# Splitting the norm-and-transpose step into chunks and placing the chunks of the next group between matmuls, in a decoder layer on eight cores

## The chip, the cores and the metric

The kernel runs on the 8 cores of one Trainium2 chip. The batch of 16 sequences is split over the cores, two to a core (NBC = 2), and no core talks to another. The metric is the device time in microseconds (us) of the slowest core. PE is TensorE (matmuls), PEld its weight loads, ACT is ScalarE, DVE is VectorE, POOL is GpSimd and SP is SyncE, which here only issues DMA.

## The reference

One decoder layer, cut to what matters here. Only the last two blocks (gates and output, MLP) are touched by the change.

```python
h = rms_norm(x, ln_mix_pre)                       # (B, 2048, 1024)
proj = h @ w_in                                   # q, kv, rotary key, stick-breaking qkv, memory q, gate logits
o_mla, o_sb, o_mem = ...                          # three attention branches, 512 columns each
gates = sigmoid(gate_logits + b_gate)             # (B, S, 3, 1024)
merged = sum(gates[:, :, i] * (o_i @ w_branch_out[i]) for i in range(3))
y = merged @ w_out
x = x + rms_norm(y, ln_mix_post)
h = rms_norm(x, ln_mlp_pre)
u = relu(h @ w_mlp_up) ** 2                       # 4096 columns
x = x + rms_norm(u @ w_mlp_down, ln_mlp_post)
```

## The kernel before

The program has four blocks, each ended by a barrier of all engines (`P.flush`): phase A for the first sequence, phase A for the second (projections and the three attentions, results to a scratch tensor `oscr` in HBM), phase C (gates, branch outputs, output projection, for both sequences) and phase D (the MLP, for both). Every instruction goes through helpers (`MM`, `TR`, `ACT`, `TS`, `TT`, `STT`) that append it to the list of its engine and note what it reads and writes; each engine runs its list strictly in the order in which Python wrote it, and semaphores stand in for the dependencies. So the order of the Python calls is the order on each engine.

`norm_transpose` takes tokens in rows, normalises them and leaves them transposed in bf16, as the matmuls need them. It has a first half on ACT and DVE (per tile of 128 tokens one `Square` with a running sum, then one `Ln` and one `Exp` for all tiles, then one scaling per tile on DVE into `hn`) and a second half of four steps `kp`, each with transposes on PE into PSUM bank 6 or 7 and two evictions with the gain, one on DVE and one on ACT. It is written out in one piece wherever it is called.

Phase C has 8 groups of 512 tokens. In group n it issues the loads of group n+1 first (`issue_loads`: `og`, the attention results, then `xr`, the rows of x; both have two buffers). The `xr` buffer of group n+1 is the one from which group n-1 is stored, so SP waits for that store's landing before it issues the load. Then it runs `norm_transpose` of group n into the one buffer `hTc`, then eight steps `e`. One step has three rounds `i`: 8 gate matmuls (`wg`), a `Sigmoid` on ACT (`t_gt`), 4 branch matmuls (`wbr`), a product on DVE; POOL sums the three. A round takes two of six PSUM banks that rotate, so a step takes all six once. At the end of the group come 64 matmuls with `wout`, four tiles `tb` of 16, each followed by `Square`, `Ln`, `Exp` on ACT, two `STT` on DVE (`t_tt`) and one add on POOL, and then the store from `xr` (`out<-t_xr`).

Phase D has 16 units of 256 tokens. The weights `wup` and `wdn` stay in SBUF. A unit has 32 steps f: `up(f)` is 8 matmuls of 256 columns into one of two banks, a `Relu` on ACT (`t_rl`) and a square on DVE (`t_uT`); `down(f)` is 4 matmuls of 512 columns into four banks that collect over the unit. `down(f-2)` is issued after `up(f)`. The load of unit n+1 (`t_x<-out`) is issued at the start of unit n, again after the landing of the store of unit n-1. At f = 20, between `up(20)` and `down(18)`, stands the whole `norm_transpose` of unit n+1 into the other one of two buffers `h2T`. After `down(31)` come `Square` (four), `Ln`, `Exp`, `STT` (`t_ttd`) and the adds on POOL of the unit's end, and the first `Relu` of the next unit stands behind them on ACT.

Of the kernel before, what the change touches and what calls it, by code (L numbers as in the profile page):

```python
# [8 lines left out]
BF16 = mybir.dt.bfloat16  # L9
I32 = mybir.dt.int32  # L10
AF = mybir.ActivationFunctionType
ALU = mybir.AluOpType
# [4 lines left out]
D = 1024  # L17
TG = 512
NG = S // TG
EPS = 1e-6  # L20
# [179 lines left out]
def TR(P, out, in_, ident, rd, wr):  # L200
    P.op("pe", lambda e: e.transpose(out=out, in_=in_, identity=ident), rd, wr)  # L201


def ACT(P, out, in_, func, rd, wr, **kw):
    P.op("act", lambda e: e.activation(out=out, in_=in_, func=func, **kw), rd, wr)  # L205


def TS(P, eng, out, in0, s1, op0, rd, wr, s2=None, op1=None):
    if op1 is None:
        P.op(eng, lambda e: e.tensor_scalar(out=out, in0=in0, scalar1=s1, scalar2=None, op0=op0), rd, wr)  # L210
    else:
        P.op(eng, lambda e: e.tensor_scalar(out=out, in0=in0, scalar1=s1, scalar2=s2, op0=op0, op1=op1), rd, wr)
# [66 lines left out]
                issue(j + depth)  # L279


def norm_transpose(P, env, tiles, gcol0, dst, dst_res, stage, tb_groups):
    ntb = len(tiles)
    junk, ss, lnv, rstd, hn = stage["junk"], stage["ss"], stage["lnv"], stage["rstd"], stage["hn"]
    for grp in tb_groups:
        a, bnd = grp[0], grp[-1] + 1
        for tb in grp:
            xa, xr = tiles[tb]
            ACT(P, junk.h[:], xa, AF.Square, [xr], [junk.r(), ss.r(tb)], accum_out=ss.h[:, tb:tb + 1])
        ACT(P, lnv.h[:, a:bnd], ss.h[:, a:bnd], AF.Ln, [ss.r(t) for t in grp], [lnv.r(t) for t in grp],  # L290
            scale=1.0 / D, bias=EPS)
        ACT(P, rstd.h[:, a:bnd], lnv.h[:, a:bnd], AF.Exp, [lnv.r(t) for t in grp], [rstd.r(t) for t in grp],
            scale=-0.5)
        for tb in grp:
            xa, xr = tiles[tb]
            TS(P, "dve", hn.h[:, tb, :], xa, rstd.h[:, tb:tb + 1], ALU.mult, [xr, rstd.r(tb)], [hn.r(tb)])
    for kp in range(4):
        bank = env.pst[:, kp % 2, :]
        bres = env.tbank[kp % 2]
        for kk in range(2):  # L300
            k = 2 * kp + kk
            for tb in range(ntb):
                TR(P, bank[:, kk * 512 + tb * 128: kk * 512 + (tb + 1) * 128], hn.h[:, tb, k * 128:(k + 1) * 128],
                   env.ident, [hn.r(tb), env.cres], [bres])
        for kk in range(2):
            k = 2 * kp + kk
            src = bank[:, kk * 512: kk * 512 + ntb * 128]
            g = env.cols[:, gcol0 + k: gcol0 + k + 1]
            if kk == 0:
                TS(P, "dve", dst[:, k, 0:ntb * 128], src, g, ALU.mult, [bres, env.cres], [dst_res])  # L310
            else:
                ACT(P, dst[:, k, 0:ntb * 128], src, AF.Copy, [bres, env.cres], [dst_res], scale=g)


def rstd_from_psum(P, env, bank_ap, bank_res, n_feat, tmp, out, cols):
# [509 lines left out]
def phase_C(P, nc, sc, env, x_d, O_d, wg_d, wb_d, wout_d, gpost_d, out_d, sbuf):  # L825
# [8 lines left out]
    xr = [sbuf(sc, "xr%d" % i, [128, 4, 1024], F32) for i in range(2)]  # L834
# [2 lines left out]
    stage = dict(junk=sbuf(sc, "junkc", [128, 1024], BF16), ss=sbuf(sc, "ssc", [128, 4], F32),  # L837
                 lnv=sbuf(sc, "lnvc", [128, 4], F32), rstd=sbuf(sc, "rstdc", [128, 4], F32),
                 hn=sbuf(sc, "hnc", [128, 4, 1024], BF16))
    hT = sbuf(sc, "hTc", [128, 8, TG], BF16)  # L840
    merged = sbuf(sc, "merged", [128, 8, TG], BF16)
    gt = [[sbuf(sc, "gt%d_%d" % (r, i), [128, TG], F32) for i in range(3)] for r in range(2)]
    ssy = sbuf(sc, "ssy", [128, 4], F32)
# [19 lines left out]
    def issue_loads(n):  # L863
        b, g = groups[n]
        t0 = g * TG
        P.dma("sp", og[n % 2].h[:], O_d[b, :, :, t0:t0 + TG].rearrange("c p t -> p c t"), og_slot[n % 2],
              writes=[og[n % 2].r()])
        P.dma("sp", xr[n % 2].h[:], x_d[b, t0:t0 + TG, :].rearrange("(t p) d -> p t d", p=128), xr_slot[n % 2],
              writes=[xr[n % 2].r(t) for t in range(4)])

    issue_loads(0)
    for n, (b, g) in enumerate(groups):
        t0 = g * TG
        if n + 1 < len(groups):
            issue_loads(n + 1)
        xb = xr[n % 2]
        ogb = og[n % 2]
        norm_transpose(P, env, [(xb.h[:, t, :], xb.r(t)) for t in range(4)], C_GPRE, hT.h, hT.r(), stage,
                       [[0, 1, 2, 3]])
        for e in range(8):  # L880
            gts = gt[e % 2]
            for i in range(3):
                bk, br = banks.get()
                c = i * 8 + e
                for k in range(8):
                    MM(P, bk, wg.h[:, e * 3 + i, k, :], hT.h[:, k, :], k == 0, k == 7, [wg.r(e), hT.r()], [br])
                ACT(P, gts[i].h[:], bk, AF.Sigmoid, [br, env.cres], [gts[i].r()], bias=cols[:, C_BG + c:C_BG + c + 1])
                bk2, br2 = banks.get()
                for k in range(4):
                    MM(P, bk2, wb.h[:, e * 3 + i, k, :], ogb.h[:, i * 4 + k, :], k == 0, k == 3, [wb.r(e), ogb.r()], [br2])  # L890
                TT(P, "dve", gts[i].h[:], bk2, gts[i].h[:], ALU.mult, [br2, gts[i].r()], [gts[i].r()])
            TT(P, "pool", gts[0].h[:], gts[0].h[:], gts[1].h[:], ALU.add, [gts[0].r(), gts[1].r()], [gts[0].r()])
            TT(P, "pool", merged.h[:, e, :], gts[0].h[:], gts[2].h[:], ALU.add, [gts[0].r(), gts[2].r()], [merged.r()])
        for tb in range(4):
            yb, (yr0, yr1) = ybanks.get()
            for half in range(2):
                for k in range(8):
                    MM(P, yb[:, half, :], merged.h[:, k, tb * 128:(tb + 1) * 128], wout.h[:, k, half * 512:(half + 1) * 512],
                       k == 0, k == 7, [merged.r(), wout.r()], [yr0 if half == 0 else yr1])
            ACT(P, stage["junk"].h[:].rearrange("p (a b) -> p a b", a=2), yb, AF.Square, [yr0, yr1], [stage["junk"].r(), ssy.r(tb)],  # L900
                accum_out=ssy.h[:, tb:tb + 1])
            ACT(P, lny.h[:, tb:tb + 1], ssy.h[:, tb:tb + 1], AF.Ln, [ssy.r(tb)], [lny.r(tb)], scale=1.0 / D, bias=EPS)
            ACT(P, rsy.h[:, tb:tb + 1], lny.h[:, tb:tb + 1], AF.Exp, [lny.r(tb)], [rsy.r(tb)], scale=-0.5)
            t_ = tt[tb % 2]
            for half in range(2):
                STT(P, t_.h[:, half * 512:(half + 1) * 512], yb[:, half, :], rsy.h[:, tb:tb + 1],
                    gbc.h[:, half * 512:(half + 1) * 512], ALU.mult, ALU.mult,
                    [yr0 if half == 0 else yr1, rsy.r(tb), gbc.r()], [t_.r()])
            TT(P, "pool", xb.h[:, tb, :], xb.h[:, tb, :], t_.h[:], ALU.add, [xb.r(tb), t_.r()], [xb.r(tb)])
        P.dma("sp", out_d[b, t0:t0 + TG, :].rearrange("(t p) d -> p t d", p=128), xb.h[:], st_slot[n % 2],  # L910
              reads=[xb.r(t) for t in range(4)])


def phase_D(P, nc, sd, env, wup_d, wdn_d, gpost_d, out_d, sbuf):
# [10 lines left out]
                 hn=sbuf(sd, "hnd", [128, 2, 1024], BF16))  # L925
    h2T = [sbuf(sd, "h2T%d" % i, [128, 8, UT], BF16) for i in range(2)]
    rl = [sbuf(sd, "rl%d" % i, [128, UT], BF16) for i in range(3)]
    uT = [sbuf(sd, "uT%d" % i, [128, UT], BF16) for i in range(4)]
    ssz = sbuf(sd, "ssz", [128, 4], F32)
    ssz2 = sbuf(sd, "ssz2", [128, 2], F32)  # L930
    lnz = sbuf(sd, "lnz", [128, 2], F32)
# [19 lines left out]

    def prep(n):
        xb_ = x1[n % 2]
        norm_transpose(P, env, [(xb_.h[:, t, :], xb_.r(t)) for t in range(2)], C_GMLP, h2T[n % 2].h, h2T[n % 2].r(),
                       stage, [[0, 1]])

    DEPTH = 2
    issue_load(0)
    prep(0)
    for n, (b, u) in enumerate(units):  # L960
        t0 = u * UT
        if n + 1 < len(units):
# [4 lines left out]
        def up(f):  # L967
            ub, ur = ubanks.get()
            for k in range(8):
                MM(P, ub[:, 0:UT], wup.h[:, k, f * 128:(f + 1) * 128], hcur.h[:, k, :], k == 0, k == 7,  # L970
                   [wup.r(f // 4), hcur.r()], [ur])
            r_ = rl[f % 3]
            u_ = uT[f % 4]
            ACT(P, r_.h[:], ub[:, 0:UT], AF.Relu, [ur], [r_.r()])
            TT(P, "dve", u_.h[:], r_.h[:], r_.h[:], ALU.mult, [r_.r()], [u_.r()])

        def down(f):
            u_ = uT[f % 4]
            for tb in range(2):
                for half in range(2):  # L980
                    zb, zr = zbank[tb * 2 + half]
                    MM(P, zb, u_.h[:, tb * 128:(tb + 1) * 128], wdn.h[:, f, half * 512:(half + 1) * 512], f == 0, f == 31,
                       [u_.r(), wdn.r(f // 4)], [zr])

        for f in range(32 + DEPTH):
            if f < 32:
                up(f)
            if f == 20 and n + 1 < len(units):
                prep(n + 1)
            if f - DEPTH >= 0:  # L990
                down(f - DEPTH)
        for tb in range(2):
# [119 lines left out]
```

How the kernel before makes its waits and increments, by code:

```python
    def _emit_stream(self, eng, e):  # L119
        waited = self.waited[eng]
        for o in self.streams[eng]:
            best = {}
            for d in o.deps:
                if d.is_dma:
                    key, sem, val = ("s", id(d.slot)), d.slot.sem, d.val
                else:
                    key, sem, val = ("e", d.eng), self.esem[d.eng], d.val
                if val > best.get(key, (None, 0))[1]:
                    best[key] = (sem, val)
            for key, (sem, val) in best.items():
                if waited.get(key, 0) >= val:
                    continue
                waited[key] = val
                e.wait_ge(sem, val)
            inst = o.fn(e)
            if o.is_dma:
                inst.then_inc(o.slot.sem, 16)
            elif o.needs_inc:
                inst.then_inc(self.esem[eng], 1)
            o.done = True
        for x in ("pe", "act", "dve", "pool"):
            if x != eng and waited.get(("e", x), 0) < self.count[x]:
                waited[("e", x)] = self.count[x]
                e.wait_ge(self.esem[x], self.count[x])
        for sl in self.slots:
            key = ("s", id(sl))
            if sl.count and waited.get(key, 0) < 16 * sl.count:
                waited[key] = 16 * sl.count
                e.wait_ge(sl.sem, 16 * sl.count)
```

## Time and profile before

| what | us |
|---|---|
| median of 2 timed runs (4539.53 and 4549.43) | 4544.48 |
| the profiled execution | 4246.24 |
| its span on the slowest core (core 3) | 4244.7 |
| spans of the eight cores | 4204.2 to 4244.7 |
| phases A, both sequences | to about 2222 |
| phase C | about 2222 to 3045 |
| phase D | about 3045 to 4244.7 |

Times in the rows are us from the start of the span of core 3. A row of the timeline has start, length, engine, line, operation, output and inputs, shape and count; in brackets stands how long the engine had been idle and what ended that. A matmul's length holds its way through the array, so the distance between two starts is the better measure of its cost.

### The profile page before, as it was taken

What the parts mean: (1) busy time and instruction counts of PE and PEld (TensorE: products, weight loads), DVE (VectorE), ACT (ScalarE), POOL (GpSimd) and SP (SyncE); (2) the same over time, 40 slices, a digit from 0 to 9 for tenths busy, and PEclk for the clock granted to TensorE, in tenths of its full rate; (3) what the DMA queues carried; (4) which work ended last, traced back from release to release, by engine and by line L of the source; (5) the groups of instructions that cost most, each with busy time, mean ns of one, the idle gap of its engine ahead of it and who ended that gap; (6) DMA issues with size and microseconds to landing.
All of it is one profiled execution on the core that took longest, in us unless ns stands there. A gap on an engine that the chain in (4) does not pass through costs nothing. (4 is left out here: it accounts for less than half of the span.)

```text
span 4244.7 us, 53166 instructions; the slowest of 8 cores (4204.2 to 4244.7 us)
## 1 busy us (share of the span) xinstructions
PE 3179.7 (75%) x16232; PEld 1489.9 (35%) x16232; DVE 1199.3 (28%) x1886; ACT 1974.1 (47%) x3434; POOL 510.8 (12%) x498
## 2 busy tenths in 40 slices
PE   4767676877475767777766887888568888888887
PEld 2222221312122222122122333333245555555555
DVE  2242423422324243242231222222212222222222
ACT  2428478499434574966972333333212222222222
POOL 1010100100110000010012233223300000000000
PEclk8778898989786878989897998899889999999998
DMA  5230310300331203021008111210381010101010
GB/s 100 47 70 19 62 28 18 60 6 6 77 65 40 53 22 71 1 50 33 1 23 171 55 55 63 86 70 21 69 134 41 21 41 21 41 21 41 21 41 21
DMA packets 98208, 199.76 MB, mean 47 GB/s; under 512 B 5392, under 2 KB 41360, under 8 KB 97936
## 3 DMA queue, kind: packets, MB, share of 16 engines
q0 software_dynamic: 48928, 82.03, 12.3%
q1 hardware_dynamic: 49008, 114.33, 7.9%
q8 instruction: 143, 2.34, 0.2%
q14 instruction: 129, 1.06, 0.1%
HBM read 232.22 MB, written 46.14 MB: 66 GB/s over the span
## 5 line engine op out<-in xcount | busy, mean ns | idle before, releaser
L205 ACT ACTIVATE t_scrA<-ps 128x512 bf16<-128x512 f32 (+5 forms) x1024 | 623.4, 651 | 128.0 <-PE ps L197 118.0
L197 PE MATMUL ps<-t_h2T,t_wup 128*128 128x256 bf16 x4096 | 556.8, 282 | 73.9 <-ACT t_rl L205 43.6
L197 PE MATMUL ps<-t_wdn,t_uT 128*128 128x512 bf16 x2048 | 549.8, 395 | 7.3 <-DVE t_uT L216 6.9
L205 ACT ACTIVATE t_rl<-ps 128x256 bf16<-128x256 f32 x512 | 195.0, 384 | 731.1 <-PE ps L197 730.0
L197 PEld LDWEIGHTS ps<-t_h2T,t_wup 128*128 128x128 bf16 x4096 | 412.8, 101 | 248.6 <-issue 97.4
L216 DVE TENSOR_TENSOR t_uT<-t_rl 128x256 bf16<-128x256 bf16 x512 | 177.2, 350 | 747.8 <-PE ps L197 606.5
L197 PE MATMUL ps<-t_hTc,t_wg 128*128 128x512 bf16 x1536 | 376.1, 389 | 13.9 <-ACT t_hTc L205 13.9
L197 PE MATMUL ps<-t_scrA,t_vaug 128*128 128x512 bf16 (+3 forms) x640 | 248.1, 388 | 171.7 <-ACT t_scrA L205 167.5
L197 PE MATMUL ps<-t_hT,ws_wch 128*128 128x512 bf16 (+1 forms) x1216 | 296.4, 397 | 90.7 <-DMA ws_wch<-w 55.0
L216 DVE TENSOR_TENSOR t_lsum<-t_lsum,t_scrA 128x1024 bf16<-128x1024 bf16 (+3 forms) x288 | 173.5, 602 | 500.2 <-ACT t_scrA L205 444.7
L197 PE MATMUL ps<-t_scrA,t_cmat 128*128 128x512 bf16 (+2 forms) x704 | 219.4, 399 | 126.3 <-ACT t_scrA L205 124.8
L205 ACT ACTIVATE t_ef<-ps 128x1024 f32<-128x1024 f32 (+3 forms) x352 | 303.3, 862 | 10.6 <-PE ps L197 10.4
L205 ACT ACTIVATE t_scrA<-t_ef 128x1024 bf16<-128x1024 f32 (+2 forms) x320 | 295.0, 922 | 0.7
L205 ACT ACTIVATE t_gt<-ps,t_cols 128x512 f32<-128x512 f32 x192 | 132.2, 689 | 343.8 <-PE ps L197 343.7
L197 PEld LDWEIGHTS ps<-t_wdn,t_uT 128*128 128x128 bf16 x2048 | 205.6, 101 | 164.7 <-issue 32.8
L228 DVE RECIPROCAL t_rec<-ps 64x512 f32<-64x512 f32 x64 | 214.9, 3358 | 139.8 <-PE ps L197 129.6
L216 DVE TENSOR_TENSOR t_gt<-ps,t_gt 128x512 f32<-128x512 f32 x192 | 132.8, 692 | 397.0 <-PE ps L197 379.8
L197 PE MATMUL ps<-t_qaug,t_kaug 128*128 128x512 bf16 (+3 forms) x640 | 244.5, 394 | 0.0
L197 PEld LDWEIGHTS ps<-t_hTc,t_wg 128*128 128x128 bf16 x1536 | 152.6, 100 | 204.4 <-issue 32.0
L197 PEld LDWEIGHTS ps<-t_hT,ws_wch 128*128 128x128 bf16 x1216 | 118.8, 103 | 259.7 <-issue 153.3
L216 POOL TENSOR_TENSOR t_x<-t_x,t_ttd 128x1024 f32<-128x1024 f32 x32 | 76.5, 2391 | 1098.2 <-DVE t_ssz L216 1096.2
L197 PE MATMUL ps<-t_og,t_wbr 128*128 128x512 bf16 x768 | 201.0, 385 | 0.0
(123 smaller groups left out, 3134.8 us busy)
## 6 DMA issues: line engine op xcount, KB each, us to landing
ws_wch<-w POOLq DMA_DIRECT2D x144, 256.0 KB, 4.7
t_xs<-x SPq DMA_DIRECT2D x32, 512.0 KB, 5.0
t_xr<-x SPq DMA_DIRECT2D x8, 2048.0 KB, 10.9
out<-t_xr SPq DMA_DIRECT2D x8, 2048.0 KB, 7.6
t_x<-out SPq DMA_DIRECT2D x16, 1024.0 KB, 4.9
out<-t_x SPq DMA_DIRECT2D x16, 1024.0 KB, 4.0
t_og<-oscr SPq DMA_DIRECT2D x8, 1536.0 KB, 12.7
t_scrA<-w1v POOLq DMA_DIRECT2D x8, 1024.0 KB, 9.8
```

The lines of the kernel that those rows point to most:

```text
L197: P.op("pe", lambda e: e.matmul(out, lhsT, rhs, start=start, stop=stop, skip_group_check=skip), rd, wr)
L205: P.op("act", lambda e: e.activation(out=out, in_=in_, func=func, **kw), rd, wr)
L216: P.op(eng, lambda e: e.tensor_tensor(out=out, in0=in0, in1=in1, op=op), rd, wr)
L228: P.op("dve", lambda e: e.reciprocal(out=out, in_=in_), rd, wr)
```

## The change

`norm_transpose` becomes `norm_transpose_chunks`, which returns five functions: the first half (statistics and scaling), and the four steps `kp`. A new `norm_transpose` calls them in a row, and phase A goes on using it. In phase C `hTc` gets a second buffer, group 0 is prepared ahead of the loop, and in group n the five chunks of group n+1 are issued ahead of steps e = 1, 3, 4, 5 and 6. In phase D the five chunks of unit n+1 are issued behind `up(f)` for f = 8, 18, 21, 24 and 27 in place of all at f = 20; `down(f-6)` takes the place of `down(f-2)`, and `uT` has eight buffers in place of four.

```diff
-def norm_transpose(P, env, tiles, gcol0, dst, dst_res, stage, tb_groups):
+def norm_transpose_chunks(P, env, tiles, gcol0, dst, dst_res, stage, tb_groups):
...
+    def stats():
+        for grp in tb_groups:
...
+            for tb in grp:
+                xa, xr = tiles[tb]
+                TS(P, "dve", hn.h[:, tb, :], xa, rstd.h[:, tb:tb + 1], ALU.mult, [xr, rstd.r(tb)], [hn.r(tb)])
+
+    chunks = [stats]
     for kp in range(4):
...
+        def tr(kp=kp):
+            bank = env.pst[:, kp % 2, :]
...
+        chunks.append(tr)
+    return chunks
+
+
+def norm_transpose(P, env, tiles, gcol0, dst, dst_res, stage, tb_groups):
+    for ch in norm_transpose_chunks(P, env, tiles, gcol0, dst, dst_res, stage, tb_groups):
+        ch()
...
-    hT = sbuf(sc, "hTc", [128, 8, TG], BF16)
+    hTs = [sbuf(sc, "hTc%d" % i, [128, 8, TG], BF16) for i in range(2)]
...
+    def prep(n):
+        xb_ = xr[n % 2]
+        return norm_transpose_chunks(P, env, [(xb_.h[:, t, :], xb_.r(t)) for t in range(4)], C_GPRE, hTs[n % 2].h,
+                                     hTs[n % 2].r(), stage, [[0, 1, 2, 3]])
+
     issue_loads(0)
+    for ch in prep(0):
+        ch()
     for n, (b, g) in enumerate(groups):
...
-        norm_transpose(P, env, [(xb.h[:, t, :], xb.r(t)) for t in range(4)], C_GPRE, hT.h, hT.r(), stage,
-                       [[0, 1, 2, 3]])
+        hT = hTs[n % 2]
+        pchunks = prep(n + 1) if n + 1 < len(groups) else []
         for e in range(8):
+            if pchunks and e in (1, 3, 4, 5, 6):
+                pchunks[{1: 0, 3: 1, 4: 2, 5: 3, 6: 4}[e]]()
...
-    uT = [sbuf(sd, "uT%d" % i, [128, UT], BF16) for i in range(4)]
+    uT = [sbuf(sd, "uT%d" % i, [128, UT], BF16) for i in range(8)]
...
-    DEPTH = 2
+    DEPTH = 6
+    NU = DEPTH + 2
     issue_load(0)
-    prep(0)
+    for ch in prep(0):
+        ch()
...
+        pchunks = prep(n + 1) if n + 1 < len(units) else []
+        sched = {8: 0, 18: 1, 21: 2, 24: 3, 27: 4}
         for f in range(32 + DEPTH):
             if f < 32:
                 up(f)
-            if f == 20 and n + 1 < len(units):
-                prep(n + 1)
+            if f in sched and pchunks:
+                pchunks[sched[f]]()
             if f - DEPTH >= 0:
                 down(f - DEPTH)
```

## Rows read from the trace of the kernel before

**Rows 1.** Core 3 by stretches: us, busy us (count) of each engine, granted PE clock, DMA

```profile
2562.00:2568.00 6.00, 5.95 (x16) 2.19 (x17) 0.16 (x1) 1.97 (x2) 0.00 (x0) 0.56 1.05 400
2568.00:2629.00 61.00, 58.96 (x274) 26.52 (x271) 16.44 (x24) 15.84 (x23) 20.01 (x16) 1.00 0.01 2
3601.00:3613.00 12.00, 9.12 (x48) 5.48 (x47) 5.72 (x10) 4.42 (x16) 4.81 (x2) 0.72 0.19 75
```

**Rows 2.** Timeline of phase C, from the output matmuls of a group to the next gates

```profile
2629.48 13.97 PE L197 MATMUL ps<-t_wout,t_merged 128*128 128x512 bf16 x64 [2.52 <-POOL t_merged L216]
2634.39 1.28 ACT L205 ACT_TABLE_LOAD   x1
2635.68 0.20 ACT L205 ACTIVATE t_lny<-t_ssy 128x1 f32<-128x1 f32 x1
...
2645.17 1.04 ACT L205 ACTIVATE t_junkc<-t_xr 128x1024 bf16<-128x1024 f32 x1
2645.43 1.60 DVE L220 SCALAR_TENSOR_TENSOR t_tt<-ps,t_rsy,t_gbc 128x512 f32<-128x512 f32 x2 [1.85 <-ACT t_rsy L205]
2650.42 0.21 ACT L205 ACTIVATE t_rstdc<-t_lnvc 128x4 f32<-128x4 f32 x1
2653.59 1.31 PEld L201 LDWEIGHTS ps<-t_cmat,t_hnc 128*128 128x128 bf16 x13 [0.56 <-issue]
2657.31 0.37 SPq L117 DMA_DIRECT2D t_xr<-x  x1
2659.95 3.33 PE L197 MATMUL ps<-t_hTc,t_wg 128*128 128x512 bf16 x8 [1.74 <-ACT t_hTc L205]
```

**Rows 3.** DMA issues of 2656 to 2659 us, of 2226 to 2260, and of the whole page

```profile
t_xr<-x SPq DMA_DIRECT2D x1, 2048.0 KB, 11.0
t_xr<-x SPq DMA_DIRECT2D x1, 2048.0 KB, 58.7
t_x<-out SPq DMA_DIRECT2D x16, 1024.0 KB, 4.9
```

**Rows 4.** Timeline, PE and SP, of phase C's group 0

```profile
2227.61 28.82 SPq L117 DMA_DIRECT2D t_xr<-x  x1
2269.66 3.57 PE L197 MATMUL ps<-t_hTc,t_wg 128*128 128x512 bf16 x8 [1.74 <-ACT t_hTc L205]
2279.45 1.89 PE L197 MATMUL ps<-t_hTc,t_wg 128*128 128x512 bf16 x8
2287.22 1.89 PE L197 MATMUL ps<-t_hTc,t_wg 128*128 128x512 bf16 x8
```

**Rows 5.** Timeline of phase D around f = 20

```profile
3568.43 1.04 PE L197 MATMUL ps<-t_h2T,t_wup 128*128 128x256 bf16 x8
3569.95 1.05 ACT L205 ACTIVATE t_junkd<-t_x 128x1024 bf16<-128x1024 f32 x1
3572.72 0.20 ACT L205 ACTIVATE t_rstdd<-t_lnvd 128x2 f32<-128x2 f32 x1
3574.56 0.67 PEld L201 LDWEIGHTS ps<-t_cmat,t_hnd 128*128 128x128 bf16 x7 [0.57 <-issue]
3577.65 1.91 PE L197 MATMUL ps<-t_wdn,t_uT 128*128 128x512 bf16 x4
3581.07 1.04 PE L197 MATMUL ps<-t_wdn,t_uT 128*128 128x512 bf16 x4
```

**Rows 6.** Timeline of phase D, one unit's end and the next one's start

```profile
3601.04 1.91 PE L197 MATMUL ps<-t_h2T,t_wup 128*128 128x256 bf16 x16
3605.83 1.86 PE L197 MATMUL ps<-t_h2T,t_wup 128*128 128x256 bf16 x8 [2.88 <-ACT t_rl L205]
3609.95 0.38 SPq L117 DMA_DIRECT2D out<-t_x  x1
3612.25 1.04 PE L197 MATMUL ps<-t_h2T,t_wup 128*128 128x256 bf16 x8
3614.33 0.37 SPq L117 DMA_DIRECT2D t_x<-out  x1
```

More of the change, by code:

```diff
@@ L279, in run @@
                 issue(j + depth)
-def norm_transpose(P, env, tiles, gcol0, dst, dst_res, stage, tb_groups):
+def norm_transpose_chunks(P, env, tiles, gcol0, dst, dst_res, stage, tb_groups):
     ntb = len(tiles)
     junk, ss, lnv, rstd, hn = stage["junk"], stage["ss"], stage["lnv"], stage["rstd"], stage["hn"]
[L285 to L296, printed above, removed]
-    for kp in range(4):
[L298 to L312, printed above, removed]
@@ new lines, in stats @@
+    def stats():
+        for grp in tb_groups:
+            a, bnd = grp[0], grp[-1] + 1
+            for tb in grp:
+                xa, xr = tiles[tb]
+                ACT(P, junk.h[:], xa, AF.Square, [xr], [junk.r(), ss.r(tb)], accum_out=ss.h[:, tb:tb + 1])
+            ACT(P, lnv.h[:, a:bnd], ss.h[:, a:bnd], AF.Ln, [ss.r(t) for t in grp], [lnv.r(t) for t in grp],
+                scale=1.0 / D, bias=EPS)
+            ACT(P, rstd.h[:, a:bnd], lnv.h[:, a:bnd], AF.Exp, [lnv.r(t) for t in grp], [rstd.r(t) for t in grp],
+                scale=-0.5)
+            for tb in grp:
+                xa, xr = tiles[tb]
+                TS(P, "dve", hn.h[:, tb, :], xa, rstd.h[:, tb:tb + 1], ALU.mult, [xr, rstd.r(tb)], [hn.r(tb)])
@@ new lines, in norm_transpose_chunks @@
+    chunks = [stats]
+    for kp in range(4):
+        def tr(kp=kp):
+            bank = env.pst[:, kp % 2, :]
+            bres = env.tbank[kp % 2]
+            for kk in range(2):
+                k = 2 * kp + kk
+                for tb in range(ntb):
+                    TR(P, bank[:, kk * 512 + tb * 128: kk * 512 + (tb + 1) * 128], hn.h[:, tb, k * 128:(k + 1) * 128],
+                       env.ident, [hn.r(tb), env.cres], [bres])
+            for kk in range(2):
+                k = 2 * kp + kk
+                src = bank[:, kk * 512: kk * 512 + ntb * 128]
+                g = env.cols[:, gcol0 + k: gcol0 + k + 1]
+                if kk == 0:
+                    TS(P, "dve", dst[:, k, 0:ntb * 128], src, g, ALU.mult, [bres, env.cres], [dst_res])
+                else:
+                    ACT(P, dst[:, k, 0:ntb * 128], src, AF.Copy, [bres, env.cres], [dst_res], scale=g)
+        chunks.append(tr)
@@ L953, in prep @@
         xb_ = x1[n % 2]
-        norm_transpose(P, env, [(xb_.h[:, t, :], xb_.r(t)) for t in range(2)], C_GMLP, h2T[n % 2].h, h2T[n % 2].r(),
-                       stage, [[0, 1]])
-    DEPTH = 2
+        return norm_transpose_chunks(P, env, [(xb_.h[:, t, :], xb_.r(t)) for t in range(2)], C_GMLP, h2T[n % 2].h,
+                                     h2T[n % 2].r(), stage, [[0, 1]])
+    DEPTH = 6
+    NU = DEPTH + 2
     issue_load(0)
-    prep(0)
+    for ch in prep(0):
+        ch()
     for n, (b, u) in enumerate(units):
@@ L972, in up @@
             r_ = rl[f % 3]
-            u_ = uT[f % 4]
+            u_ = uT[f % NU]
             ACT(P, r_.h[:], ub[:, 0:UT], AF.Relu, [ur], [r_.r()])
@@ L977, in down @@
         def down(f):
-            u_ = uT[f % 4]
+            u_ = uT[f % NU]
             for tb in range(2):
```

## The prediction

> **What bounds the kernel now.** I read the spans of the cores first (4204 to 4245 us, so no core or die stands out and core 3 may speak for all), then the chain of waits and the windows, and then the timeline of one group of phase C and one unit of phase D. Nothing of phase A changes: its calls come in the old order. In both later phases TensorE is the bound as long as it is fed. In phase C the steps e run with hardly a gap and at granted clock 1.00, the 2.4 GHz level [rows 1]; one step takes 2287.22 - 2279.45 = 7.77 us [rows 4]. In phase D the reader should take from the timeline a beat of 0.87 us for every `up` and every `down` (the two pieces from 3577.65 to 3581.07 in rows 5 take 3.42 at the low clock, which is twice that).
>
> Two kinds of gap break this. In phase C, TensorE has done with a group at 2629.48 + 13.97 = 2643.45 and begins the next gates at 2659.95, 16.5 us later [rows 2]: statistics, scaling, transposes, evictions in series. After it the clock is at 0.56 for a while [rows 1], that is mostly at 1.2 GHz; steps 0 of group 0 took 9.79 against 7.77, a loss of 2.0 us [rows 4]. In phase D `up(20)` starts at 3568.43, `down(18)` could follow at 3569.30 and starts at 3577.65: 8.35 us, and the low clock adds 3.42 - 1.74 = 1.7 [rows 5]. The other gap of a unit is at its start: `up(2)` waits until 3605.83 for the `Relu` of `up(0)`, which stands on ScalarE behind the statistics of the unit before [rows 6].
>
> **What the change takes away.** Seven gaps of 16.5 + 2.0 = 18.5 us in phase C (130 us) and fifteen of 10.05 us in phase D (151 us), together 281 us, 6.6% of the execution. This is the price of the old order, not yet the gain.
>
> **What it adds on TensorE.** The transposes no longer hide in a gap. Thirteen weight loads of them take 1.31 us [rows 2], 0.10 each, so 32 cost 3.2 us in a group; seven take 0.67 in phase D [rows 5], so 16 cost 1.5 us in a unit. Their evictions are 0.35 to 0.69 us on engines that are idle most of the time [rows 1], and they have banks 6 and 7 to themselves; I cost them at nothing, because ScalarE and VectorE have some 5 us free in each step e and over 1 us in each f. Without that cover it would be up to 8 x 0.7 us in a group.
>
> **What it adds as a wait: phase C.** The first chunk now stands on ScalarE ahead of the sigmoids of step 1. Its `Square` reads the `xr` of the next group, and that load is issued only when the store of the group before has landed: at 2657.31, 13.9 us after the end T of the output matmuls [rows 2], and it lands 11.0 us later [rows 3], at T + 24.9. Before, this same load had a whole group of time; now it is wanted about 8 us after T. Behind the waiting `Square` all sigmoids are queued, behind these the products on VectorE, and TensorE has six banks, which is step 1 and no more: at T + w + 15.5 it must stop, where w is what it already waited at the group's border. It goes on when the first sigmoid of step 1 is done. From `Square` to the end of `Exp` are 2650.63 - 2645.17 = 5.5 us [rows 2]. `Ln` and `Sigmoid` need different tables, so two table loads come in, each 1.28 long [rows 2], and a sigmoid of 0.69: 5.5 + 2.6 + 0.7 = 8.8, so T + 33.7. Waits together are then w + (33.7 - 15.5 - w) = 18.2 us whatever w is. Against 16.5 that is 1.7 worse, with the transposes 4.9 worse, the loss by the clock as before.
>
> Here a rule bears on the sum. The row shows a table load at 2634.39 of 1.28 us and `Ln` starting at 2635.68, with no pause [rows 2]. The Trainium skill, page ScalarE: Activation LUTs, section What ACT_TABLE_LOAD costs, gives about 2.66 us for a switch, with a drain; by it the two switches would put the restart 2.8 us later. This trace does not show the drain, and I go by the row.
>
> So six groups (1 to 6) lose 4.9 each, 29 us. Group 0 had no gap of this kind inside it: its load of group 1 is issued at 2227.61 and takes 58.7 us [rows 3, 4], to 2286.3, so sigmoids come at 2295.1, while TensorE wants its bank at 2287.22 [rows 4]; 8 us, with 3.2 for transposes and 2.0 for the clock 13 us. Group 7 prepares nothing and loses its gap of 18.5; in its place stands at most the eviction of the last output tile, to 2645.43 + 1.60 = T + 3.6 [rows 2]: 15 us gained. Phase C: 29 + 13 - 15 = 27 us slower. Its bounds: with the load 1.5 us earlier and no 2.0 for the clock 27 - 9 - 14 = 4, with 2 us of low clock at each border more, 41.
>
> **Phase D.** Count from the start of a unit's first `up`, 3601.04. The load of the next unit is issued at +13.3, here 4.38 us behind the store's issue [rows 6]; over the 14 such pairs of SP's timeline the distance is 4.07 to 6.24, mean 4.54, so +13.45, and it takes 4.9 [rows 3]: +18.35. The chunk of f = 8 is reached earlier. `up(2)` starts at +4.8 [rows 6]. With depth 6, seven `up` and two `down` follow to the end of `up(8)`, 9 x 0.87 = 7.8 us, and some 2.5 for the low clock (four pieces from 3605.83 to 3612.25 took 6.42 in place of 3.5 [rows 6], the granted clock there being 0.72 [rows 1]): +15.1. ScalarE then stands at the `Square` until +18.35, works until 3572.92 - 3569.95 = 3.0 later [rows 5], and the `Relu` of `up(9)` is done at +21.8. TensorE has two banks: it gets through `down(2)`, `up(9)`, `down(3)`, `up(10)`, `down(4)` and stops at +19.4. A wait of 2.4 us, between nothing and 4.1 (the largest distance), and behind it between nothing and 1.7 us of low clock as in rows 5; I take 1.0, since the shorter gap in rows 6 brought a low clock as well. A unit gains 10.05 - 1.5 - 2.4 - 1.0 = 5.15 us. Unit 0 doesn't wait for the load, but has four `down` more to do behind its last weights, 3.5 us: about the same. Phase D: 15 x 5.15 = 77 us faster; bounds 15 x 2.75 = 41 and 15 x 8.55 = 128.
>
> Depth 6 itself is worth nothing that I can find: `down(0)` was not what waited at the start of a unit, `up(2)` was, for a `Relu` that keeps its place on ScalarE. What it does is keep `down` supplied during the wait at f = 8.
>
> **The sum.** 4246 + 27 - 77 = 4196 us for an execution like the profiled one, 1.2% less. The timed runs are 298 us longer than the profiled execution, and no row says where. If that lies in TensorE's streaming (298 of 3180 us busy, 9%), then waits that a DMA or ScalarE ends grow shorter by as much as TensorE arrives later: 0.09 x 15.5 = 1.4 us in 7 groups, 0.09 x 14.6 = 1.3 us in 14 units, 28 us. With this the forecast is 4544 + 27 - 77 - 28 = 4466 us, 1.7% faster. Without it, 4494.
>
> **Rivals.**
> 1. The load in phase D comes in time: the wait and the low clock behind it vanish, 14 x 3.4 less the 18 already taken, 30 us: 4436. For it: only 2.4 us are missing. Against: rows 6. Chance 0.17.
> 2. Neither load is waited for, as the plan of the change has it: phase C then keeps 130 - 22 for transposes - 15 at the borders = 93, phase D 128: 4323. Against it stands the place of the store in SP's queue. Chance 0.04.
> 3. The waits are dearer than I have them: 41 us lost in C, 41 gained in D, so 4544: the stall is moved, not hidden. This is the change not doing what it says. For it: in C the border gap comes back in step 2 almost to the microsecond. Chance 0.19.
> 4. Slower: the denser stream of C and D is granted less clock. Its place is the streaming of C and D, 8 x 76 + 16 x 55.5 = 1500 us, by the beats above. It turns the gain into a loss from 78/1500 = 5% on; at twice that, 150 us, the time is 4616. For it: the timed runs are 7% over the profiled one, which some such loss could be. Against: the dense stretches of steps e stand at 1.00 [rows 1]. The Trainium skill, page TensorE: Matmul & The Clock Gate, section Part 1: The HAM clock gate, has a limiter that slows a whole die once three of its cores run dense matmuls; all eight do so here, and this trace doesn't show it. Chance 0.04.
>
> **How the numbers follow.** Forecast 0.56, its own range 4430 to 4500 as the clock losses and the 28 us fall. A measurement of this kernel can tell about 2%, 91 us. Below 4453 lie rivals 1 and 2 nearly whole and a quarter of the forecast: 0.35. Above 4635 lies the far end of rival 4, which I round up to 0.03. The rest, 0.62, is within 2%. The range, 4400 to 4550, leaves out rival 2, rival 4 and the outer ends.
>
> **What the changed kernel's profile would show.** In phase C: no transposes between groups, a pause of TensorE of some 15 us ahead of step 2 in groups 1 to 6, ended by ScalarE, whose first `Square` waits for the `xr` load; four table loads in a group; a group period near 102 us (the stores were about 97.5 apart). In phase D: no gap at f = 20, a gap of 2 to 3 us ahead of `up(11)`, the start of a unit as before, units 5 us shorter. The forecast is wrong if that load lands otherwise than 14 + 11 us after T, if the low clock appears where I have none, or if a granted clock below 1.00 shows inside dense stretches.

## The result, and the profile after

The changed kernel took 4255.35 us (median of 11 runs, 4192.72 to 4433.75), the kernel before 4242.59 (median of 10, 4236.43 to 4549.43). The ratio is 0.9918, with a 95% interval of 0.9891 to 0.9945: 0.8% faster; it leaves out runs in which a die was granted a lower clock and took longer, about half of the changed kernel's, and by their times the two behind the 4544.48 us as well. Seven of the ten runs of the kernel before took 4236 to 4254 us, as its profiled execution did (4246.24). The profiled execution of the changed kernel took 4197.98 us.

Where did the time go? Both traces have a load at the head of phase C and one at the head of phase D that mark the phases. First before, then after (timeline of SP: start, length, what).

```profile
2221.98 0.34 SPq L117 DMA_DIRECT2D t_gbc<-gpost  x1
3049.75 0.35 SPq L117 DMA_DIRECT2D t_gbd<-gpost  x1
```

```profile
span 4196.4 us, 52729 instructions; the slowest of 8 cores (4156.6 to 4196.4 us)
...
2209.57 0.34 SPq L117 DMA_DIRECT2D t_gbc<-gpost  x1
3065.38 0.35 SPq L117 DMA_DIRECT2D t_gbd<-gpost  x1
```

Phase C went from 827.8 to 855.8 us, 28.0 longer. Phase D went from 4244.7 - 3049.75 = 1194.9 to 4196.4 - 3065.38 = 1131.0 us, 63.9 shorter. Together that is -36 us, 0.85% of 4240. (Phases A, where nothing changed, differ by 12 us between these two executions, each told from its own slowest core; so I compare phases and not spans.)

How far does the slowest core speak for the others? The same two rows, read on all eight cores, give for phase C 818.7 to 827.8 us before (median 824.8) and 828.8 to 855.8 after (median 839.3): longer on every core, but by 14.5 us in the median and by 28.0 on the slowest. Phase D has medians of 1195.3 and 1130.8, so there the 64 us hold for all.

**Phase C.** The timeline of group 3 of the changed kernel, from the last output matmuls of the group before to the restart of TensorE; in brackets the idle time before and what ended it. Compare it with [rows 2].

```profile
2556.85 1.89 PE L197 MATMUL ps<-t_hTc,t_wg 128*128 128x512 bf16 x8
2563.22 0.38 SPq L117 DMA_DIRECT2D out<-t_xr  x1
2571.52 1.03 PE L197 MATMUL ps<-t_og,t_wbr 128*128 128x512 bf16 x4
2571.64 0.37 SPq L117 DMA_DIRECT2D t_xr<-x  x1
2583.67 1.06 ACT L205 ACTIVATE t_junkc<-t_xr 128x1024 bf16<-128x1024 f32 x1 [18.91 <-DMA t_xr<-x]
...
2588.61 1.28 ACT L205 ACT_TABLE_LOAD   x1
2589.91 0.20 ACT L205 ACTIVATE t_lnvc<-t_ssc 128x4 f32<-128x4 f32 x1
...
2590.43 1.28 ACT L205 ACT_TABLE_LOAD   x1
2590.51 2.74 DVE L210 TENSOR_SCALAR t_hnc<-t_xr,t_rstdc 128x1024 bf16<-128x1024 f32 x4 [24.87 <-ACT t_rstdc L205]
2591.72 1.84 ACT L205 ACTIVATE t_gt<-ps,t_cols 128x512 f32<-128x512 f32 x3
2592.56 3.48 PE L197 MATMUL ps<-t_hTc,t_wg 128*128 128x512 bf16 x8 [20.01 <-ACT t_gt L205]
```

The reader should see that the border is gone (the gates start at 2556.85 right behind the output matmuls) and that the gap stands 15 us later. ScalarE sat idle for 18.91 us with the sigmoids of step 1 queued behind a `Square` whose data had not come; TensorE ran out of banks after step 1 and waited 20.01 us. The load was issued 14.8 us after the border and landed 11.9 later. In groups 1, 2, 4 and 5 the border and the pause share the sum, as in these rows of the same timeline; the first rows also show what a chunk of eight transposes costs TensorE, 2396.69 - 2396.25 = 0.44 us.

```profile
2354.66 1.89 PE L197 MATMUL ps<-t_hTc,t_wg 128*128 128x512 bf16 x8 [2.87 <-DVE t_tt L220]
2386.04 3.57 PE L197 MATMUL ps<-t_hTc,t_wg 128*128 128x512 bf16 x8 [15.67 <-ACT t_gt L205]
...
2396.25 0.61 PE L201 MATMUL ps<-t_cmat,t_hnc 128*128 128x128 bf16 x8
2396.69 1.89 PE L197 MATMUL ps<-t_hTc,t_wg 128*128 128x512 bf16 x8
...
2456.41 1.89 PE L197 MATMUL ps<-t_hTc,t_wg 128*128 128x512 bf16 x8 [0.28 <-DVE t_tt L220]
2487.58 3.57 PE L197 MATMUL ps<-t_hTc,t_wg 128*128 128x512 bf16 x8 [18.05 <-ACT t_gt L205]
```

2.87 + 15.67 = 18.5 and 0.28 + 18.05 = 18.3: what TensorE no longer waits at the border it waits ahead of step 2. On this core the six groups come to 18.3 to 20.0 us. How much it is depends on when the load lands: on six of the cores it mostly took 9.5 us, and border and pause come to 16.8 to 17.1 in the mean of the groups, hardly more than the 16.5 of the old gap. On cores 4 and 5 it took 10.4 to 11.9, and they come to 18.8 and 19.0; these two have the longest phase C (851.6 and 855.8 us) and core 5 sets the time of the kernel. In c_only below the slow loads (10.8 to 12.9 us) are on cores 0 and 1 instead, so they do not belong to a place.

**Phase D.** One unit of the changed kernel, TensorE with the rows of ScalarE and SP that explain it:

```profile
3591.92 1.91 PE L197 MATMUL ps<-t_h2T,t_wup 128*128 128x256 bf16 x16
3596.70 5.82 PE L197 MATMUL ps<-t_h2T,t_wup 128*128 128x256 bf16 x40 [2.87 <-ACT t_rl L205]
3600.82 0.38 SPq L117 DMA_DIRECT2D out<-t_x  x1
3605.20 0.37 SPq L117 DMA_DIRECT2D t_x<-out  x1
3609.30 1.03 PE L197 MATMUL ps<-t_wdn,t_uT 128*128 128x512 bf16 x4
3610.04 1.06 ACT L205 ACTIVATE t_junkd<-t_x 128x1024 bf16<-128x1024 f32 x1 [3.46 <-DMA t_x<-out]
3613.77 1.86 PE L197 MATMUL ps<-t_h2T,t_wup 128*128 128x256 bf16 x8 [3.44 <-ACT t_rl L205]
3628.06 0.39 PE L201 MATMUL ps<-t_cmat,t_hnd 128*128 128x128 bf16 x4
3628.29 1.03 PE L197 MATMUL ps<-t_wdn,t_uT 128*128 128x512 bf16 x4
```

The 8.35 us at f = 20 are gone, and a chunk of four transposes costs 0.23 us (3628.06 to 3628.29). But `up(11)` waits for the `Relu` of `up(9)`, which stands behind the `Square`, which waits for the load. Over the phase the list of waits says it in two rows:

```profile
PE ps L197 <- ACT t_rl L205: 98.2, 29, 5.6
ACT t_junkd L205 <- DMA t_x<-out: 58.1, 14, 5.6
```

Before, the first of them stood at 43.6 us for 15 times; 54.6 us in 14 units are new, 3.9 us each. The clock is seen in the windows (us, busy us and counts, granted clock, DMA):

```profile
3613.00:3617.00 4.00, 3.23 (x15) 1.91 (x16) 2.11 (x5) 1.18 (x4) 0.00 (x0) 0.58 0.02 6
3617.00:3650.00 33.00, 33.00 (x241) 22.70 (x239) 6.39 (x22) 8.74 (x22) 0.00 (x0) 1.00 0.01 1
2596.00:2640.00 44.00, 44.00 (x230) 20.90 (x228) 12.63 (x20) 14.38 (x21) 13.91 (x11) 1.00 0.00 1
```

Behind the new pause the clock is mostly at 1.2 GHz for a few us; the dense stretches of both phases stand at 2.4 GHz as before.

### The profile page after: what moved, and what is told of

Same layout as the page of the kernel before. It is cut to its first block and busy times, and to the rows that moved or that the text cites. A ratio compares the mean times of both kernels' runs of the same rounds, so it can differ in the third digit from the quotient of the medians.

```text
span 4196.4 us, 52729 instructions; the slowest of 8 cores (4156.6 to 4196.4 us)
## 1 busy us (share of the span) xinstructions
PE 3116.3 (74%) x16232; PEld 1467.5 (35%) x16232; DVE 1182.9 (28%) x1886; ACT 1984.6 (47%) x3448; POOL 510.9 (12%) x498
## 5 line engine op out<-in xcount | busy, mean ns | idle before, releaser
L197 PE MATMUL ps<-t_wdn,t_uT 128*128 128x512 bf16 x2048 | 525.6, 388 | 0.0
L205 ACT ACTIVATE t_ef<-ps 128x1024 f32<-128x1024 f32 (+3 forms) x352 | 302.6, 860 | 11.9 <-PE ps L197 11.8
## 6 DMA issues: line engine op xcount, KB each, us to landing
t_xr<-x SPq DMA_DIRECT2D x8, 2048.0 KB, 11.1
t_og<-oscr SPq DMA_DIRECT2D x8, 1536.0 KB, 13.6
```

Of the source, the lines that this page charges most:

```text
L197: P.op("pe", lambda e: e.matmul(out, lhsT, rhs, start=start, stop=stop, skip_group_check=skip), rd, wr)
```

## The experiments

Theory: in both phases the first chunk is issued before the load that it reads can have landed, and every later `Sigmoid` or `Relu` is queued behind it on ScalarE, so TensorE stops when its banks are full. Rivals: the statistics and table loads themselves stop it; or the phases' shares are chance. For each kernel the length of the phase is told from the same two SP rows and the end of the span, and for phase D the mean distance of two stores over ten units, from the third to the thirteenth. All c_ kernels are the change in phase C alone and all d_ kernels the change in phase D alone, each with the edit that is shown; the other phase is that of the kernel before.

| kernel | ratio (95%) | phase C, us | phase D, us | unit of D, us |
|---|---|---|---|---|
| before | 1 | 827.8 | 1194.9 | 70.64 |
| the change | 0.9918 (0.9891 to 0.9945) | 855.8 | 1131.0 | 66.21 |
| c_only | 1.0032 (0.9983 to 1.0082) | 868.4 | | |
| c_late | none | 738.7 | | |
| c_data | 0.9737 (0.9660 to 0.9814) | 729.8 | | |
| d_only | none | | 1135.6 | 65.85 |
| d_only5 | 0.9806 (0.9631 to 0.9980) | | 1133.0 | 66.16 |
| d_late | 0.9688 (0.9659 to 0.9716) | | 1062.6 | 60.91 |
| d_x3 | 0.9815 (0.9782 to 0.9848) | | 1117.2 | 64.80 |
| d_x3early | 0.9639 (0.9523 to 0.9754) | | 1062.0 | 61.05 |
| d_depth2 | 0.9719 (0.9680 to 0.9759) | | 1066.7 | 61.84 |
| d_depth2_late | 0.9636 (0.9461 to 0.9810) | | 1061.8 | 61.51 |
| both_late | 0.9503 (0.9434 to 0.9571) | 739.3 | | |
| combo | 0.9342 (0.9175 to 0.9509) | | | |

Where a ratio is missing, too few runs could be compared. A single trace tells the length of a phase to some 10 us: the change and c_only have the same phase C, and their slowest cores differ by 12.6 us. The ratios of d_only5, d_x3early, d_depth2_late and combo come from one round, in which the runs of the kernel before that count are 4240 to 4245 us and one of 4297.33. That one makes their intervals wide and lifts their base by up to 18 us, so these four may read 0.4% low.

**c_only: phase C of the change with phase D of the kernel before.** No edit beyond that.

> The change in phase C alone, phase D as before. Theory (the first Square of the next group waits for the xr load, and the pause at the group's border comes back ahead of step 2): phase C 27 us longer, some 4268 us against 4241, ratio 1.006 (1.002 to 1.010). Rival (phase C is hidden as planned, and it is phase D that falls short): 93 us less, 4148 us, ratio 0.978.

The ratio is 1.0032, within the range expected, and not below 0.998, so phase C does not gain. On the slowest core the trace has phase C 40.6 us longer than before (the change's own had 28.0), in the median of the cores 13.6 (838.4), with ScalarE waiting 120.5 us for `xr` in seven groups and TensorE 128.1 us for `t_gt`. The rival with 93 us gained is out.

**c_late: the chunks of phase C later.**

```diff
-            if pchunks and e in (1, 3, 4, 5, 6):
-                pchunks[{1: 0, 3: 1, 4: 2, 5: 3, 6: 4}[e]]()
+            if pchunks and e in (4, 5, 6, 7):
+                for ci in {4: (0,), 5: (1,), 6: (2,), 7: (3, 4)}[e]:
+                    pchunks[ci]()
```

> Phase C alone, its five chunks ahead of steps 4, 5, 6 and 7 (two at 7) in place of 1, 3, 4, 5, 6. Theory (only the landing of the load is too late): the load lands 25 us after the border, step 4 comes at 31 us, so no wait for it; ScalarE's own 8.8 us of statistics and table loads against 7.8 us of banks leave a pause of up to 1.4 us a group. Seven groups gain 18.5 - 3.2 - 1.4 - 1.9 = 12 us: 84 us less, 4157 us, ratio 0.980. Rival (the statistics and the two table loads on ScalarE stop TensorE wherever they stand): a pause of 8 us or more stays and the ratio is 0.992 or more.

Phase C took 738.7 us, 89 less than before (84 expected), and the two runs that could be compared took 4151.82 and 4152.48 us (4157 expected). The waits of `t_junkc` for `xr` and of the gates for `t_gt` are no longer in the list. What is left: the transposes at step 5 wait for the scaling, 0.45 us at a time as here.

```profile
2647.67 0.22 PE L201 MATMUL ps<-t_cmat,t_hnc 128*128 128x128 bf16 x1 [0.45 <-DVE t_hnc L210]
2648.33 0.22 PE L201 MATMUL ps<-t_cmat,t_hnc 128*128 128x128 bf16 x1 [0.45 <-DVE t_hnc L210]
```

**c_data: chunks where the change has them, but no load to wait for.** The statistics and the scaling for group n+1 read the rows of group n, so the gates are computed from the wrong group.

```diff
     def prep(n):
-        xb_ = xr[n % 2]
+        xb_ = xr[max(n - 1, 0) % 2]
```

> Phase C alone, chunks at steps 1, 3, 4, 5, 6 as in the change, but the statistics and the scaling for the next group read the rows of the current group, which are in SBUF already (the gates of groups 1 to 7 are thus those of the group before). The same work on every engine, the same table loads, no wait for a load. Theory: as with the late chunks, pause up to 1.4 us, ratio 0.980 (0.977 to 0.984). Rival (ScalarE's work and table loads make the pause): ratio as with the change in phase C alone, about 1.00.

The ratio is 0.9737; its interval holds the expected 0.980 near its upper end, and phase C took 729.8 us, 98 less than before. The work, the order and the four table loads of a group are those of the change; only the wait is gone, and with it the pause. What ScalarE's work costs TensorE at step 1 is the one row that is left, 1.0 us a group:

```profile
PE ps L197 <- ACT t_gt L205: 6.8, 7, 1.0
```

So the pause is the load's, and the table loads are not what makes it.

**d_only and d_only5: phase D of the change with phase C of the kernel before.** One kernel, run twice.

> The change in phase D alone, phase C as before. Theory: 64 us less, as the two traces say for this phase (1194.6 to 1130.6), some 4177 us against 4241, ratio 0.985 (0.981 to 0.989). With the phase C part alone it must add up to the whole change, 0.992. Rival (the two parts are not independent, phase C's share was chance between cores): this part alone gives 0.992 or 0.980.

> The phase D part alone once more, beside the two kernels above on one chip, since too few of its runs could be compared. Theory: 0.985 (0.981 to 0.989). Together with the depth run: depth 2 at f = 8 gave 0.972, so depth 6 at f = 8 costs 12 thousandths, 3.6 us a unit, the length of the pause ahead of up(11).

Phase D took 1135.6 and 1133.0 us in the traces, 59 and 62 less than before, with units of 65.85 and 66.16 us. The only ratio, 0.9806, has an interval too wide to tell 0.985 from 0.980; the three runs that count took 4173.60, 4174.83 and 4180.88 us, where 4177 was expected. The parts add up within what the traces can tell: 28 to 41 us lost in one, 59 to 64 gained in the other, 36 gained in all.

**d_late: the statistics behind up(14).**

```diff
-        sched = {8: 0, 18: 1, 21: 2, 24: 3, 27: 4}
+        sched = {14: 0, 18: 1, 21: 2, 24: 3, 27: 4}
```

> Phase D of the change alone, the statistics behind up(14) in place of up(8). Theory (the pause of 3.6 us ahead of up(11) and the low clock behind it come from the wait for the x1 load, which lands some 18 us after the unit's start): both go, 14 x 4.8 = 67 us less than the phase D change alone, ratio 0.969 (0.966 to 0.973). Rival (ScalarE's 3 us of statistics stop TensorE by themselves): the ratio stays at 0.980 or more.

Measured 0.9688, and a unit of 60.91 us, 4.9 less than d_only's (4.8 expected). ScalarE does the same work; the wait for `t_x` is gone, and TensorE waits for `t_rl` only at the units' starts again (44.3 us, 15 times).

**d_x3: three x1 buffers.** The load need not wait for a store to land any more.

```diff
-    x1 = [sbuf(sd, "x1_%d" % i, [128, 2, 1024], F32) for i in range(2)]
+    x1 = [sbuf(sd, "x1_%d" % i, [128, 2, 1024], F32) for i in range(3)]
...
-        xb_ = x1[n % 2]
+        xb_ = x1[n % 3]
```

> Phase D of the change alone, statistics at f = 8 as in the change, but three x1 buffers in place of two, so that the load of unit n+1 no longer waits for the store of unit n-1. Theory: the load lands long before f = 8; as with the late statistics, ratio 0.969 (0.966 to 0.973). Rival (the place of the chunk matters, not the load): as the phase D change alone, 0.985.

This missed: 0.9815 in place of 0.969. Neither theory nor rival had the mechanism. The load did not come "long before f = 8". SP's timeline and the DMA issues of this kernel around one unit's start:

```profile
3246.79 0.38 SPq L117 DMA_DIRECT2D out<-t_x  x1
3247.28 0.41 SPq L117 DMA_DIRECT2D t_x<-out  x1
```

```profile
out<-t_x SPq DMA_DIRECT2D x1, 1024.0 KB, 4.9
t_x<-out SPq DMA_DIRECT2D x1, 1024.0 KB, 8.2
```

The load still stands behind the store in SP's queue, and the store waits for POOL's last add. It is issued 0.5 us behind the store in place of some 4.5, but runs beside it and takes 8.2 us in place of 4.9 (7.9 in the median of all), so it lands only about a us sooner, and ScalarE still waits 3.3 us a unit (46.5 in 14).

**d_x3early: three buffers, and the load a unit ahead.** On top of d_x3:

```diff
     issue_load(0)
+    issue_load(1)
...
-        if n + 1 < len(units):
-            issue_load(n + 1)
...
+            if f == 16 and n + 2 < len(units):
+                issue_load(n + 2)
```

> Phase D of the change alone with statistics at f = 8 and depth 6, three x1 buffers, and the load of unit n+2 issued behind up(16) of unit n, ahead of the store of unit n in SP's queue. Theory (with three buffers alone the load still stood behind the store in SP's queue, 4 us earlier than before, and took 8.2 us beside the store in place of 4.9, so ScalarE still waited): now no wait at f = 8, ratio 0.969 (0.966 to 0.973), as with the late statistics. Rival (the 3 us of statistics at f = 8 stop TensorE as well): ratio 0.978 or more.

Measured 0.9639, with an interval of 0.952 to 0.975 that holds the expected 0.969 and not 0.978, and a unit of 61.05 us like d_late's. Here the statistics stand at f = 8 with depth 6, as in the change, and no `Square` waits for `t_x`. With d_late this pins it from both sides: the same chunk later, or the same load earlier.

**d_depth2: `DEPTH = 2` in place of 6, all else as in d_only.**

> Phase D of the change alone with down(f-2) as before in place of down(f-6). Theory (the depth is worth nothing: what waits is up, for a bank or a Relu): ratio as for the phase D change alone, 0.985, within 0.002. Rival (the four more up ahead of down(0) shorten the low clock at the unit's start from some 2.5 to 1.3 us, or keep down supplied at f = 8): 1.2 us or more a unit, 18 us, ratio 0.989 or more.

This missed on the other side: 0.9719, and a unit of 61.84 us, 4.0 less than d_only. Depth 6 is not worthless, it costs as much as the pause of 3.9 us. Its trace shows the statistics coming without a wait:

```profile
3502.67 0.39 ACT L205 ACTIVATE t_rl<-ps 128x256 bf16<-128x256 f32 x1 [1.35 <-PE ps L197]
3502.95 1.05 ACT L205 ACTIVATE t_junkd<-t_x 128x1024 bf16<-128x1024 f32 x1
```

Before `up(8)` depth 2 has six `down` behind it and depth 6 has two. The four that lie between are 4 x 0.87 = 3.5 us, by which ScalarE comes to the chunk later, when the load has landed.

**d_depth2_late: both.**

> Phase D of the change alone with both: down(f-2) as in the kernel before and the statistics behind up(14). Theory (depth 6 costs only because f = 8 is reached four down, 3.5 us, sooner, and without the wait for the load it is worth nothing either way): ratio as with the late statistics at depth 6, 0.969, within 0.003. Rival (depth 6 costs by itself, for instance by the clock at the unit's start): 0.965 or less; rival (depth 6 gains by itself once no load is waited for): 0.973 or more.

The ratio, 0.9636, is too loose (0.946 to 0.981) to tell the three cases apart. The traces are closer: phase D 1061.8 against 1062.6 us, units of 61.51 and 60.91. So without the wait depth 6 does little, at most 0.6 us a unit in its favour.

**both_late: c_late's phase C and d_late's phase D.**

> The whole change with both placements made later: phase C chunks ahead of steps 4 to 7, phase D statistics behind up(14). Theory: the gains of the two phases add up, 84 + 131 = 215 us less, 4026 us, ratio 0.949 (0.944 to 0.956). Rival (the denser stream is granted less clock): the granted clock of steps e or of the middle of a unit falls under 1.00 and the ratio stays over 0.96.

Measured 0.9503 (0.9434 to 0.9571), 0.949 expected. The two gains add up, and the profiled phase C is c_late's. The rival's condition did show, on two cores: from 3850 to 3880 us cores 4 and 5 stream without a pause at a granted clock of 0.82, their `up` and `down` 1.05 us apart in place of 0.87, while core 7 of the same die stands at 1.00. Core 5:

```profile
3850.00:3880.00 30.00, 30.00 (x183) 19.03 (x181) 6.06 (x19) 9.32 (x23) 0.00 (x0) 0.82 0.01 1
```

These two have a phase D of 1098 us, the other six 1056.6 to 1069.7, and this execution took 4048.61 us, the two others that count 4020.56 and 4016.57. So the rival's price was paid once and in small, and the ratio stayed at 0.950.

**combo: the version to which the runs point.** Phase C with transposes at steps 6 and 7, phase D with the statistics behind up(16), depth 8 and the unit's end cut in four. The main lines:

```diff
+                for ci in {4: (0,), 6: (1, 2), 7: (3, 4)}[e]:
...
+        return {0: lambda: sq(0), 1: lambda: fin(0), 2: lambda: sq(1), 3: lambda: (fin(1), store())}
...
             if f < 32:
                 up(f)
+            if f in tail:
+                tail[f]()
+            if f == 4 and n + 1 < len(units):
+                issue_load(n + 1)
```

> The version to which the runs point. Phase C: statistics ahead of step 4, transposes ahead of steps 6 and 7 (two chunks each). Phase D: statistics behind up(16), depth 8 with ten uT buffers, and the end of a unit (Square, Ln, Exp, STT, adds) cut in four and issued behind up(0) to up(3) of the next unit, so that a Relu no longer stands behind all of it. Theory: beside the 0.950 of both placements made late, 1.6 us in each of 7 groups (the transposes no longer wait for the scaling) and 4 us in each of 15 units (the pause of 2.9 us ahead of up(2) and part of the low clock behind it), 70 us: ratio 0.934 (0.928 to 0.942). Rival (the pause at a unit's start moves to down(0), which waits for its banks): 0.945 or more.

Measured 0.9342, at the expected 0.934, but with an interval of 0.9175 to 0.9509 that overlaps both_late's. It beats the kernel before and the change; that it beats both_late is likely and not shown by the ratios. That the number was met owes something to the base of its round: against the runs of 4240 to 4245 us its two runs, 3984.57 and 3976.30, give 0.938. In its trace cores 0 and 1 have a granted clock of 0.81 over most of phase D, and cores 2 and 3 of the same die 1.00. Cores 0 and 3, 3200 to 3600 us:

```profile
3200.00:3600.00 400.00, 393.61 (x2271) 245.58 (x2309) 96.81 (x249) 111.97 (x306) 24.03 (x10) 0.81 0.08 30
3200.00:3600.00 400.00, 390.43 (x2750) 261.09 (x2748) 122.58 (x306) 134.98 (x375) 33.60 (x14) 1.00 0.11 38
```

A unit takes 69.4 us on core 0 and 58.7 on core 3. The rest is read from core 6, at full clock as well. There the pause ahead of `up(2)` has become two of 0.6 us:

```profile
3427.18 1.91 PE L197 MATMUL ps<-t_h2T,t_wup 128*128 128x256 bf16 x16 [0.60 <-ACT t_rl L205]
3429.66 4.08 PE L197 MATMUL ps<-t_h2T,t_wup 128*128 128x256 bf16 x32 [0.57 <-ACT t_rl L205]
```

A unit takes 58.9 us there (stores from 3201.43 to 3790.60, ten units), 60.9 in both_late on the same core: 2.0 us, half of the 4 that I had expected. Phase D is 1028.3 us against 1060.0, phase C in the median of the cores 726.6 against 735.6: 41 us of the 70 forecast.

## Why the prediction was right and wrong

**The stated time was wrong, by its base.** 4466 us were forecast and 4255 came. "The timed runs are 298 us longer than the profiled execution, and no row says where", and from it 4544 + 27 - 77 - 28: this is the step that failed. The 298 us were no property of the kernel: seven of its ten runs took what the profiled execution took. With them falls the 28 us for a TensorE that streams more slowly; no run shows it. As a ratio the forecast was 0.983, a gain of 78 us where phases C and D gave 36: 28 of the missing 42 are this term and 13 are phase D's, below. Without the 28 us the ratio was 0.988, just below the measured interval of 0.9891 to 0.9945.

**The sum ahead of that step met its number by luck.** It had 4196 us for an execution like the profiled one, and the profiled execution of the change took 4197.98. But phases C and D changed by -36 us where it had -50; the other 12 are phases A, in which nothing changed and which by chance were that much shorter in this execution.

**Phase C was right in mechanism; its size was met on the slowest core, in part by luck.** 27 us longer were forecast; 28.0 came on the slowest core and 14.5 in the median of the cores, both inside the bounds of 4 and 41. Waits of w + (33.7 - 15.5 - w) = 18.2 us were forecast whatever w is. That holds for a load that lands 11.0 us after its issue: core 5 (11.1 in the median, 11.9 in the group shown) has 19.0 in the mean, the six cores with 9.5 have 16.8 to 17.1. The group period of core 5 grew from 97.4 to 102.3 us (six distances of its stores: 101.6 to 103.5), by the forecast 4.9. But in it the transposes cost 4 x 0.44 = 1.8 us, not 3.2, and the waits grew by 2.5, not 1.7: two terms were off and nearly cancel.

**The cost of table loads** went as [rows 2] had it: 1.28 us for each, `Ln` 0.02 us behind the first. The drain that the Trainium skill adds in ScalarE: Activation LUTs, section What ACT_TABLE_LOAD costs, does not show in the changed kernel's rows either.

**Phase D was 13 us too good.** 77 were forecast, 63.9 came. The mechanism was right, and `up(11)` restarts at +21.9 in the mean of fourteen units (21.85 in the one shown) against +21.8 forecast. Terms of the sum were mis-sized. The starts of the matmuls of units 1 to 14, with 0.867 us for a piece, give in the mean:

| term, us a unit | forecast | measured |
|---|---|---|
| low clock at the unit's start, before / changed | 2.5 / 2.5 | 2.2 / 0.9 |
| gap at f = 20 and low clock behind it, before | 8.35 + 1.7 | 8.4 + 1.5 |
| pause ahead of `up(11)` | 2.4 | 3.9 |
| low clock behind that pause | 1.0 | 2.0 |
| transposes | 1.5 | 0.9 |
| gain | 5.15 | 4.34 |

The longer pause cost nothing. With less low clock at the start ScalarE came to the chunk sooner and waited longer, for a load that lands at a fixed time: 0.9 + 3.9 is what 2.5 + 2.4 was. The term that failed is the low clock behind the pause, 2.0 us in place of 1.0 and up to 2.9 where I had bounded it at 1.7. The kernel before lost 0.4 us less to the clock than my terms had, and the transposes gave 0.6 back. That is 0.8 us a unit, 11 us in fourteen. The other 2 are the ends: with unit 0 and the stretch ahead of it phase D gained 0.7 us in place of 5.15, and its last unit ended 2.4 us sooner than before.

**"Depth 6 itself is worth nothing that I can find" was wrong.** I had the numbers for it in the count of pieces ahead of `up(8)`, and compared depth 6 only with itself. With the statistics at f = 8 depth 6 costs 4.0 us a unit (d_depth2 against d_only): it makes the wait that it then bridges. With the statistics late it costs nothing.

**The rivals.** Rivals 1 and 2, loads in time, did not happen, but the experiments made them happen: phase D with no wait is 132 us shorter than before (bound: 128), phase C 89 to 98 (93). Rival 3, the waits dearer until nothing is gained, has part of the truth: of the 50 us forecast for C and D together 36 came. Rival 4, less clock for the denser stream, did not show on core 5, whose windows above stand at 1.00. It did show for a while on two others: cores 6 and 7 run the start of phase D, from about 3125 to 3268 us, at 0.81, then at 1.00 again. Core 7, 3215 to 3230 us:

```profile
3215.00:3230.00 15.00, 15.00 (x93) 9.47 (x91) 2.56 (x9) 3.64 (x9) 0.00 (x0) 0.81 0.01 1
```

These two have the longest phase D (1135.5 and 1138.0 us) and are not the slowest cores. I had named a granted clock below 1.00 inside dense stretches as a sign of being wrong; it is there, at a price that core 5 did not pay. The Trainium skill, page TensorE: Matmul & The Clock Gate, section Part 1: The HAM clock gate, has a limiter that slows a whole die once three of its cores run dense matmuls. The traces agree in that dense stretches can be slowed, and not in the whole die: here, in both_late and in combo, 0.81 to 0.82 was on two cores of a die while others of the same die stood at 1.00. What sets it off no run here shows.

## What to carry to other kernels

Before a preparing step is moved up, ask when its input lands and who stands behind it: on an in-order engine a chunk that waits for a load stops everything queued after it, so the gap that was to be hidden comes back where the buffers run out. Count from the event that frees the load's buffer (here a store, which is queued on SP after the end of the previous unit), and place the chunk behind that time; here a move of three steps in one phase and six in the other turned 0.8% into 5%. A deeper software pipeline also brings early chunks forward in time, and a wait with a fixed end swallows whatever is saved ahead of it.

## What the runs showed of the hardware

- A load of 1 MB issued 0.5 us behind a store of 1 MB took 8.2 us to land, and 4.9 alone; the store took 4.9 in place of 4.0. A third buffer gained 1.1 to 1.4 us a unit, far less than the 4 us of order that it removed.
- A pause of 2.87 us at a unit's start (3.24 in one unit) was followed by low clock in eight units and not in six, at the same work. So the same kernel loses 0 or some 1.5 us at the same place.
- The same 2 MB load in the same place mostly took 9.5 us on six cores of the changed kernel and 10.4 to 11.9 on cores 4 and 5. Where the waits depend on it, these cores set the time.
- Two cores of a die streamed at a granted clock of 0.81 for some 800 us (3200 to 3990 in combo) beside two at 0.98 to 1.00 with the same work.
